# Hybrid decoder block: w_qkv loaded as f32 in four pieces and cast on chip, constants' loads moved

## The edit

- w_qkv goes as float32 in four pieces (2 k-slices each) through SyncE's queue into a staging area; ScalarE casts the even slice of each piece and VectorE the odd one. TensorE multiplies blocks 0 to 2 piece by piece.
- The pre-norm gain and the q, k, v bias come from HBM already repeated for 128 rows. `bug` and the sinks are loaded by ScalarE's queue, first of all. VectorE scales `bug` after it has evicted blocks 0 and 1.
- w_u is requested once the second piece has landed. Loads of tile 1 no longer wait for w_qkv.
- In the steady state the norm of block 3 of tile t+2 (its square, root, norm, store and transposing load) comes some steps later in tile t.

```diff
@@ -75,11 +75,11 @@
     w_down = din("w_down", [32, 128, 1024])
-    b_qkv = din("b_qkv", [1, 768])
+    b_qkv = din("b_qkv", [128, 768])
     b_ug = din("b_ug", [128, 20])
...
     attn_sinks = din("attn_sinks", [1, 8])
-    g_mix_pre = din("g_mix_pre", [1, D])
+    g_mix_pre = din("g_mix_pre", [128, D])
     g_mix_post = din("g_mix_post", [1, D])
@@ -171,6 +171,7 @@
 
+    stage = at("stage", [128, 8, 768], F32, zone_mix + 24576)
     zone_h = zone_mix + 49152
@@ -324,6 +325,9 @@
             sp.dma_start(out=x_buffer(n, b), in_=x_d[rows(n, b), :]).then_inc(*inc(x_loaded(n, b), n, b, by=16))
+
+        def load_wqkv(c):
+            sp.dma_start(out=stage[:, 2 * c:2 * c + 2, :], in_=w_qkv[:, 2 * c:2 * c + 2, :]).then_inc(*inc("w_qkv%d" % c, by=16))
 
@@ -379,14 +383,16 @@
         load_x(0, 0)
-        const(gpre[:], g_mix_pre.partition_broadcast(128), "c_gpre")
-        for b in range(1, 4):
-            load_x(0, b)
-        const(bqkv[:], b_qkv.partition_broadcast(128), "c_qkv")
-        const(bug[:], b_ug, "c_bug")
-        const(sink8[:], attn_sinks.partition_broadcast(128), "c_sink")
+        const(gpre[:], g_mix_pre, "c_gpre")
+        load_x(0, 1)
+        load_x(0, 2)
+        load_wqkv(0)
+        load_wqkv(1)
+        load_x(0, 3)
+        load_wqkv(2)
+        load_wqkv(3)
+        const(bqkv[:], b_qkv, "c_qkv")
         const(pscale[:], pool_scale, "c_small", "pscale")
-        sp.wait_ge(*ge("w_qkv1"))
         load_x(1, 0)
@@ -407,8 +413,6 @@
                     store_h2(t - 1, 2)
-                if t + 2 < NT:
-                    norm_out(t + 2, 3)
             if t == 0:
@@ -416,12 +420,13 @@
                 load_res(0, 1)
-            if 0 < t and t + 2 < NT:
-                norm_back(t + 2, 3)
             if t >= 1:
...
                     load_res(t, 1)
+            if 0 < t and t + 2 < NT:
+                norm_out(t + 2, 3)
+                norm_back(t + 2, 3)
             if t == LAST - 1:
@@ -653,13 +658,13 @@
             h_transposes(0, b)
-        pe.wait_ge(*ge("w_qkv0"))
-        for b in range(3):
-            qkv(0, b, range(4))
-        h_transposes(0, 3)
-        pe.wait_ge(*ge("w_qkv1"))
-        for b in range(3):
-            qkv(0, b, range(4, 8))
+        for c in range(4):
+            pe.wait_ge(*ge("wca", c))
+            pe.wait_ge(*ge("wcv", c))
+            for b in range(3):
+                qkv(0, b, range(2 * c, 2 * c + 2))
+            if c == 2:
+                h_transposes(0, 3)
         qk_transposes(0, 0)
@@ -843,10 +848,17 @@
 
+        def cast_wqkv(c):
+            sc.wait_ge(*ge("w_qkv%d" % c))
+            sc.copy(out=wqkv[:, 2 * c, :], in_=stage[:, 2 * c, :]).then_inc(*inc("wca", c))
+
         def table(name, tab):
...
 
+        with nc.allow_non_contiguous_dma(reason="small constant load"):
+            sc.dma_start(out=bug[:], in_=b_ug).then_inc(*inc("c_bug", "", by=16))
+            sc.dma_start(out=sink8[:], in_=attn_sinks.partition_broadcast(128)).then_inc(*inc("c_sink", "", by=16))
         sc.wait_ge(*ge("c_pool", "mhalf"))
@@ -854,10 +866,14 @@
         copy_hT(0, 0)
+        cast_wqkv(0)
         copy_hT(0, 1)
-        table("cost", cost)
+        cast_wqkv(1)
         copy_hT(0, 2)
         pre_square(0, 3)
+        table("cost", cost)
+        cast_wqkv(2)
+        cast_wqkv(3)
         copy_hT(0, 3)
@@ -913,6 +929,8 @@
                     gate(t, fo, 1)
+                if 0 < t <= NT - 3 and fo == 1:
+                    pre_square(t + 2, 3)
             if t < 0:
@@ -926,8 +944,6 @@
                     pool_in(n, b)
-                    if 0 <= t < NT - 3 and b == 3:
-                        pre_square(t + 3, b)
                 if a == 0 and b == 1:
@@ -1005,6 +1021,10 @@
 
+        def cast_wqkv(c):
+            ve.wait_ge(*ge("w_qkv%d" % c))
+            ve.tensor_copy(out=wqkv[:, 2 * c + 1, :], in_=stage[:, 2 * c + 1, :]).then_inc(*inc("wcv", c))
+
         def score_max(a, hs):
@@ -1099,6 +1119,9 @@
                 norm(0, 1)
+                cast_wqkv(0)
+                norm(0, 2)
+                cast_wqkv(1)
                 ve.wait_ge(*ge("c_act", "sint"))
@@ -1107,8 +1130,9 @@
                                                            op0=ALU.min, op1=ALU.max)))
-        norm(0, 2)
+        cast_wqkv(2)
         norm(0, 3)
+        cast_wqkv(3)
         ve.wait_ge(*ge("c_pool", "mask"))
@@ -1121,10 +1145,10 @@
         after(ve.reciprocal(out=invc[:], in_=invc[:]))
+        qkv(0, 0)
+        qkv(0, 1)
         ve.wait_ge(*ge("c_bug", ""))
         same("c_dve", "consts", as_=after(ve.tensor_scalar(out=bug[:, 4:20], in0=bug[:, 4:20], scalar1=0.5, scalar2=None, op0=ALU.mult)))
-        qkv(0, 0)
-        qkv(0, 1)
         qkv(0, 2)
@@ -1164,7 +1188,7 @@
                     residual(t - 1, 3)
-                if fo == 1 and 0 < t <= NT - 3:
+                if fo == 3 and 0 < t <= NT - 3:
                     norm(t + 2, 3)
@@ -1323,15 +1347,12 @@
         po.memset(up[:, :, 0:16], 0.0).then_inc(*inc("halo", "zero"))
-        po.wait_ge(*ge(x_loaded(0, 0), 0, 0))
-        for half in range(2):
-            po.dma_start(out=wqkv[:, 4 * half:4 * half + 4, :], in_=w_qkv[:, 4 * half:4 * half + 4, :]).then_inc(
-                *inc("w_qkv%d" % half, by=16))
         root(PRE, 0, 0, "presq", EPS)
...
         root(PRE, 0, 2, "presq", EPS)
+        root(PRE, 0, 3, "presq", EPS)
+        po.wait_ge(*ge("w_qkv1"))
         po.dma_start(out=wu[:], in_=w_u).then_inc(*inc("w_u", by=16))
-        root(PRE, 0, 3, "presq", EPS)
         cast_mix(0)
@@ -1355,6 +1376,8 @@
                     merge(t, fo - 1)
+                if 0 < t <= NT - 3 and fo == 2:
+                    root(PRE, t + 2, 3, "presq", EPS)
                 if t == 0 and fo in SQUARES_2:
@@ -1388,7 +1411,7 @@
                     rope(n, b)
-                if 0 <= t < NT - 3:
+                if 0 <= t < NT - 3 and b < 3:
                     root(PRE, t + 3, b, "presq", EPS)
@@ -1456,10 +1479,10 @@
         "w_down": f(w_down)[0].reshape(32, 128, 1024),
-        "b_qkv": f(qkv_columns(bi[None, :])),
+        "b_qkv": f(np.broadcast_to(qkv_columns(bi[None, :]), (128, 768))),
         "b_ug": f(np.concatenate([bi[0:512].reshape(4, 128), bi[1280:3328].reshape(16, 128)], axis=0).T),
         "pool_scale": f(f(pool_scale)[0].reshape(4, 128).T),
-        "attn_sinks": f(attn_sinks)[0:1], "g_mix_pre": f(g_mix_pre)[0:1], "g_mix_post": f(g_mix_post)[0:1],
+        "attn_sinks": f(attn_sinks)[0:1], "g_mix_pre": f(np.broadcast_to(f(g_mix_pre)[0:1], (128, D))), "g_mix_post": f(g_mix_post)[0:1],
         "g_mlp_pre": f(g_mlp_pre)[0:1], "g_mlp_post": f(g_mlp_post)[0:1],
```

More of the change, by code:

```diff
@@ L31 @@
     "presq", "hTc", "u", "qkev", "gp", "ga", "ex", "yat", "fused", "postsq", "x1sq", "relu", "ffsq", "c_act",
-    "h", "qkvp", "cp", "sk", "nm", "ptm", "rec", "y_last", "t12", "mixn", "x1", "h2", "diff", "act", "ffn", "c_dve",
+    "h", "qkvp", "cp", "sk", "nm", "ptm", "rec", "wca", "wcv", "y_last", "t12", "mixn", "x1", "h2", "diff", "act", "ffn", "c_dve",
     "rs", "win", "halo", "pn", "merged", "rope", "y", "c_pool")
@@ L222, in build_once @@
         ev.sem[name] = es.enter_context(nc.semaphore(name))
-    dma_events = ["c_gpre", "c_qkv", "c_sink", "c_bug", "c_small", "c_gains", "w_qkv0", "w_qkv1", "w_u", "w_out", "gpost2"]
+    dma_events = ["c_gpre", "c_qkv", "c_sink", "c_bug", "c_small", "c_gains", "w_qkv0", "w_qkv1", "w_qkv2", "w_qkv3", "w_u", "w_out", "gpost2"]
     dma_events += ["w_mix%d" % f for f in range(8)] + ["cast%d" % c for c in range(16)] + ["wl%d" % c for c in range(16)]
```

## The program it belongs to

```python
def reference(x, g_mix_pre, w_in, b_in, w_pool, pool_scale, attn_sinks, w_branch_pool,
              w_branch_attn, w_out, g_mix_post, g_mlp_pre, w_up, w_down, g_mlp_post):
    h = _rmsnorm(x, g_mix_pre[l])
    proj = jnp.einsum('bsd,de->bse', h, w_in[l]) + b_in[l]
    u_pool, q, k, v, gates = jnp.split(proj, IN_SPLITS, axis=-1)
    y_pool = _multiscale_pool(u_pool, w_pool[l], pool_scale[l])
    q = _partial_rotary(q.reshape(B, S, N_Q_HEADS, HEAD_DIM), cos, sin)
    k = _partial_rotary(k.reshape(B, S, N_KV_HEADS, HEAD_DIM), cos, sin)
    v = v.reshape(B, S, N_KV_HEADS, HEAD_DIM)
    y_attn = _sliding_window_sink_attention(
        q.reshape(B, S, N_KV_HEADS, GROUP, HEAD_DIM), k, v, attn_sinks[l])
    g = jax.nn.sigmoid(gates.astype(jnp.float32)).astype(x.dtype)
    g_pool, g_attn = g[..., :D_MODEL], g[..., D_MODEL:]
    merged = (g_pool * jnp.einsum('bsc,cd->bsd', y_pool, w_branch_pool[l])
              + g_attn * jnp.einsum('bsc,cd->bsd', y_attn, w_branch_attn[l]))
    x = x + _rmsnorm(jnp.einsum('bsd,de->bse', merged, w_out[l]), g_mix_post[l])
    h2 = _rmsnorm(x, g_mlp_pre[l])
    ff = jnp.einsum('bsf,fd->bsd',
                    jnp.square(jax.nn.relu(jnp.einsum('bsd,df->bsf', h2, w_up[l]))), w_down[l])
    return x + _rmsnorm(ff, g_mlp_post[l])
```

## The kernel as it stood

| | |
|---|---|
| time, median of 3 | 1604.87 us (1604.43 to 1606.34) |
| profiled execution | 1603.79 us, span of its slowest core 1602.4 us |
| TensorE busy | 1556.0 us (97%) |
| VectorE, ScalarE, GpSimd busy | 697.2, 548.1, 549.0 us |
| TensorE busy, 0 to 10, 10 to 20, 20 to 30, 30 to 40, 40 to 50 us | 0.00, 3.81, 8.36, 3.48, 9.93 us |
| TensorE busy, 140 to 800 us | 654.78 of 660 us |
| granted clock, 30 to 40 us / 40 to 50 us | 0.75 / 0.91 of full |

### Profiler output for the unedited kernel

How to read it: one execution, slowest core, us unless ns; L and a number is a source line. 1 busy time by engine, 2 the same in 40 slices (tenths; PEclk the granted TensorE clock), 3 DMA queues, 4 the chain that set the end, 5 groups by cost and what they waited for, 6 DMA issues and landing times.

```text
span 1602.4 us, 25213 instructions; the slowest of 8 cores (1595.9 to 1602.4 us)
## 1 busy us (share of the span) xinstructions
PE 1556.0 (97%) x7928; PEld 717.1 (45%) x7928; DVE 697.2 (44%) x1097; ACT 548.1 (34%) x1336; POOL 549.0 (34%) x697
## 2 busy tenths in 40 slices
PE   3899999999999999999999999999999999999998
PEld 2444444444444444444444444444444444444443
DVE  4566858576766657545123032042141240330421
ACT  3665545454545445334123022031131130220320
POOL 3756767677676746310110110200201201102001
PEclk9999999999999999999999999999999999999999
DMA  9765857576766635587130130120120301201101
GB/s 203 144 144 106 218 99 211 106 207 109 191 126 178 112 107 131 149 292 228 42 105 1 53 79 1 71 62 10 70 53 27 100 6 53 79 1 66 40 1 66
DMA packets 103152, 162.22 MB, mean 101 GB/s; under 512 B 64112, under 2 KB 64112, under 8 KB 102128
## 3 DMA queue, kind: packets, MB, share of 16 engines
q1 hardware_dynamic: 100128, 132.81, 28.2%
q0 software_dynamic: 2896, 27.79, 11.1%
HBM read 125.45 MB, written 65.01 MB: 119 GB/s over the span
## 4 chain that ended last, share of the span: by engine, by line
PE 91%; DVE 2%; issue 2%; DMA 2%; POOL 1%; ACT 1%; SPq 0%; DVEq 0%; POOLq 0%; ACTq 0%
PE ps L737 14%; PE pb L620 11%; PE pt L737 7%; PE pa L758 7%; PE pa L757 7%; PE pv L737 7%; PE pb L757 6%; PE pb L758 6%; PE pa L635 6%; PE pa L649 3%; PE pb L525 3%; PE pa L650 3%; PE ps L555 3%; DMA bug<-b_ug 2%; PE pb L526 2%
## 5 line engine op out<-in xcount | busy, mean ns | idle before, releaser
L1235 POOL TENSOR_SCALAR stats<-stats 128x1 f32<-128x1 f32 x127 | 30.0, 236 | 791.5 <-ACT tmp L967 690.2
L1204 DVE TENSOR_TENSOR act<-rl 128x512 bf16<-128x512 f32 x256 | 190.1, 747 | 221.1 <-ACT rl L952 220.0
L737 PE MATMUL ps<-h2T,wup 128*128 128x512 bf16 x1024 | 231.5, 379 | 0.0
L620 PE MATMUL pb<-hT,wmix 128*128 128x512 bf16 x960 | 226.0, 380 | 0.8 <-ACT wmix L827 0.5
L757 PE MATMUL pa<-wdn,act 128*128 128x512 bf16 x512 | 194.0, 379 | 0.0
L758 PE MATMUL pa<-wdn,act 128*128 128x512 bf16 x512 | 194.0, 379 | 0.0
L757 PE MATMUL pb<-wdn,act 128*128 128x512 bf16 x480 | 181.9, 379 | 0.0
L758 PE MATMUL pb<-wdn,act 128*128 128x512 bf16 x480 | 181.9, 379 | 0.0
L737 PEld LDWEIGHTS ps<-h2T,wup 128*128 128x128 bf16 x1024 | 100.2, 98 | 120.8
L620 PEld LDWEIGHTS pb<-hT,wmix 128*128 128x128 bf16 x960 | 87.3, 98 | 101.4 <-issue 12.6
L814 ACT ACTIVATE prob<-ps,att 128x129 f32<-128x129 f32 x256 | 91.0, 369 | 101.5 <-DVE att L1019 97.1
(11 more groups left out here) (196 smaller groups left out, 2309.3 us busy)
## 6 DMA issues: line engine op xcount, KB each, us to landing
xres<-x SPq DMA_DIRECT2D x34, 512.0 KB, 4.7
xb<-x_d SPq DMA_DIRECT2D x32, 512.0 KB, 3.2
y<-xb SPq DMA_DIRECT2D x31, 512.0 KB, 2.6
xin<-x SPq DMA_DIRECT2D x30, 512.0 KB, 5.4
x_d<-xres SPq DMA_DIRECT2D x30, 512.0 KB, 4.7
h_d<-h2b SPq DMA_DIRECT2D x32, 256.0 KB, 2.7
s_wup<-w_up POOLq DMA_DIRECT2D x16, 512.0 KB, 6.1
s_wdn<-w_down POOLq DMA_DIRECT2D x16, 512.0 KB, 5.8
```

The costliest lines, as they stand in the source:

```text
L620: m = pe.matmul(bank[f], lhsT=wmix[:, fo, c0:c0 + 128], rhs=hT[:, t % 3, k, :], start=k == 0, stop=k == 7)
L737: m = pe.matmul(bank[4 + j % 4], lhsT=wup[:, j, k, :], rhs=h2T[:, t % 2, k, :], start=k == 0, stop=k == 7)
L1204: ve.tensor_tensor(out=act[:, j, :], in0=r, in1=r, op=ALU.mult).then_inc(*inc("act", t, j))
```

## Expected

The prediction took TensorE to bound the whole kernel, with the change acting mainly on the first 40 us. Transposes at 35.7 instead of 37.0 plus 1.2 us of cold stretch made 2.5: 1604.9 - 2.5, about 1602 us, range 1595 to 1608.

## Timing with the edit

About level: a run takes 0.33% less time than it did.

The changed kernel took 1599.08 us against 1605.51 us (medians of 18 runs each); the ratio is 0.9967, with a 95% interval from 0.9956 to 0.9978. Its profiled execution took 1598.83 us, with a span of 1597.8 us on the slowest core, now core 4. The forecast was 1602 us.

What follows compares the result with a forecast made beforehand.

Steps and rivals of the forecast that it cites:

- this wait: Kernel start: VectorE idles 6.4 us until the small load of `bug` lands, evicting only at 34.28; the change removes that.
- the new path of w_qkv: Kernel start: the last piece of w_qkv replaces `bug` on VectorE's path, with first eviction 5 us after that piece.
- The last piece and the bias: Kernel start, SyncE's queue: last w_qkv piece at 28 us, bias at 31, so eviction at 33 and transposes at 35.7.
- the start of w_u: Kernel start: w_u's load starts after the second w_qkv piece, at about 17 us, and slows SyncE's queue.
- the rate beside GpSimd's queue: Kernel start: next to GpSimd's queue, SyncE's queue moved only 0.38 MB in 14 us, against 286 GB/s otherwise.
- 5 us of cast and constants: VectorE at the start: casting the last piece, 0.8 us, then 4.2 us of constants before the first eviction.
- The sum at the start: First query/key transposes at 35.7 us instead of 37.0, plus 1.2 us of cold stretch spared: 2.5 us in all.
- The term for the cold clock: TensorE behind the first wait: the shorter wait spares about half of the cold stretch, some 1.2 us.
- The norm of block 3 counted as nothing: Steady state: the later norm of the fourth block gains nothing, as TensorE is busy 654.8 of 660 us.
- The strongest other side: Kernel start: GpSimd's queue starves SyncE's, bias lands at 37 us rather than 31, kernel takes 1608 us; no own chance given.

## Review

### Why the prediction held, and where its steps were off

**What it forecast.** 1602 us, within 1595 to 1608, most likely faster. The kernel took 1599.08 us against 1605.51 before, a ratio of 0.9967 (0.9956 to 0.9978). The direction and the cause were right. The size was not: 2.5 us of gain were forecast, and the mean over the cores fell by 5.2 us and the median of the slowest by 6.4. The number held because the range was wide.

**The main cause.** At the start VectorE sat idle for 6.4 us (on the slowest core) until a 10 KB load, the gate bias, had landed. Only then did it evict the first q, k, v block, on which the first query/key transposes wait. The change takes this wait away. With nothing but the loads of the gate bias and the sinks moved to ScalarE's queue, and the scaling of the bias put behind two evictions, the transposes came at 31.4 us in the mean of the cores instead of 34.4, and the mean span fell from 1600.6 to 1596.5 us. The whole change reaches 1595.4, so this part alone gives 4.1 of 5.2 us. The prediction named this wait, and that step was right. Whether the move of the load or the later scaling would do without the other was not tried.

**The parts overlap.** The prediction treated the new path of w_qkv as a price. It is a second cure for the same wait. With the gate bias back on SyncE's queue and ahead of the evictions, but w_qkv loaded the new way, the transposes came at 31.5 us, and the gate bias landed by 25.8 us on every core instead of by 33.8. With both, they came at 31.3. The new path added to the moved bias, with the norm as it was, changed nothing in the mean span: 1596.5 us with it and without it.

**The last piece and the bias were put too late.** The prediction had the load of w_u, the next weight on GpSimd's queue, start at 17 us, the last piece of w_qkv land at 28 and the q, k, v bias at 31. On the slowest core they were 22.7, 25.0 and 26.0 (issued at 7.6, landed 18.4 later). The first step that failed is the start of w_u. The prediction read only its semaphore, the second piece, and not its place in GpSimd's program, behind the root of block 3, which waits for a square that ends at 21.6 us. With w_u asked for ahead of that root (17.8 us), the bias came late as feared: VectorE waited 2.7 us for it and evicted at 32.5 us on the slowest core, where the prediction had 33. The mean transposes came at 34.2 us and the mean span lost 2.5 us. So the program's order kept the crowding away. That the 32.5 us come so near to the prediction's 33 is luck in part: its 33 were the last piece at 28 plus 5 us of work, but in that run the last piece was cast at 25.2, and the bias, put at 31, came at about 32.4. The prediction had taken the 0.38 MB of SyncE's queue between 20 and 34 us as the rate beside GpSimd's queue. Those were 414 mostly small packets. With w_u asked for early the same queue moved 516 packets in that stretch, and they held 1.48 MB.

**From the last piece to the eviction** the prediction counted 5 us of cast and constants. It was 4.9 (25.03 to 29.90 us), and this chain of VectorE is what now sets the first eviction on the slowest core. The piece is not alone in setting its start: VectorE came free for it only at 24.9 us, behind the third piece's cast and the norm of block 3. The cast itself took 0.56 us where 0.8 was estimated.

**The sum at the start.** The first transposes were to come 1.3 us earlier. They came 4.4 us earlier on the slowest core (37.0 to 32.6) and 3.1 in the mean of the cores. The term for the cold clock (the products behind the wait that run at the lower level), 1.2 us, failed in the mean. On the slowest cores it is there: from the transposes to the first attention scores TensorE took 5.3 us before and 4.5 after, with seven and four of its eight 512-column products at 0.63 us instead of 0.38. But in the mean of the cores this stretch took 4.5 us before and 4.7 after. TensorE still waited 2.8 to 4.3 us ahead of the transposes on every core, also on two where it had waited 0.3 us before and had run all eight products at 0.38. With only the gate bias moved it waited 2.1 us at most and took 3.5 us; on six of eight cores none of the eight products took 0.63. So beside the single move the new path of w_qkv costs 1.2 us there.

**The norm of block 3 counted as nothing.** It is small but not nothing. Putting it back in the changed kernel lengthened the stretch from the output projection to the MLP from 546.5 to 548.1 us and the mean span by 1.1 us. Moved alone in the kernel before it gave 0.8 us of mean span, with one norm of VectorE at 4.76 us, behind which TensorE waited 1.1. The prediction saw TensorE busy for 654.8 of 660 us there and took the remaining 5.2 us as out of reach. Of the 2.2 us that this stretch gained, the 0.6 left are open: each kernel's stretches come from one execution.

**The strongest other side**, 1608 us by a starved SyncE queue, did not come about. Even with w_u asked for early the median was 1601.3 us.

**Why a small load was late.** Before, between 20 and 34 us, GpSimd's queue moved 320 packets with 2.00 MB and SyncE's 414 packets with 0.38 MB: more packets and a fifth of the bytes. The Trainium skill, "DMA: Bandwidth & Descriptors", section "Queues, rings and completion order", says that each DMA engine goes round its queues packet by packet. The trace agrees as far as it goes: SyncE's queue of small packets moved no fewer packets than the other and far fewer bytes, and a 10 KB load took 29.0 us. The section "Issuing engines are not separate DMA queues" of the same page says that loads issued by different engines share the same 16 DMA engines. Moving the gate bias to ScalarE's queue helped all the same, as it was issued at 1.1 us and landed after 4.4, ahead of the x, gain and bias loads that stood before it on SyncE's queue.

### What to carry to other kernels

A tiny load can set the start of a kernel: look up who waits for it, and either move the load to the front of a free queue or its consumer behind the urgent work. A change with several parts may cure one wait several times over, so each part is to be tried alone before its price and its worth are added up. For when a transfer starts, read the issuing engine's program above it, not only the semaphore that guards it, and look at all cores, since the slowest is what counts and another core may have another limit. A shorter wait of TensorE can be worth something of its own beside the earlier start: the two kernels whose transposes began at 31.3 and 31.4 us differed by 1.2 us in what came right behind.

### What was not expected of the hardware

The cores of one launch start unequally. Before, the gate bias held VectorE up by 6.4 us on core 3, by 5.0 on core 2, by 1.6 on core 4 and not at all on core 6, and the slowest core's time took the worst of it. In the profiled executions the first transposes lay 6.0 us apart before and 2.2 after. At the end little of this is left. Over the runs that means count, the slowest core stood 3.5 us above the mean of the cores before (1604.1 against 1600.6) and 3.2 after (1598.6 against 1595.4), as in three of 14 runs of the changed kernel a core still took 1603 to 1604 us. With the gate bias moved alone it was 3.2 (1599.8 against 1596.5), and with the new path of w_qkv beside it and the norm as it was 1.9 (1598.4 against 1596.5), from six runs each. So that the new path brings the cores closer at the end is not shown.

With the norm moved alone, one norm of VectorE took 4.76 us where 1.28 to 1.40 is usual, and ended 1.1 us after three operations of GpSimd that stood back to back from 200.20 to 203.47 us. In the changed kernel the same norm, just ahead of the same three operations, took 1.28 us, and the first of the three took 1.68 us instead of 1.28. The norm had started 0.73 us ahead of it there, and 0.40 here. The Trainium skill, "SBUF — State Buffer", section "Who interferes with whom", says that a VectorE operation with two SBUF inputs and a GpSimd operation that reads SBUF block each other, the later one waiting for the whole of the other. The norm reads two SBUF tensors, and the changed kernel agrees, as GpSimd's operation started later and was the longer one. With the norm moved alone it is not so: by the recorded starts the norm came first too, and yet it was the norm that lasted, about as long as three operations in a row. That the port is the cause was not tried.
